# The low parts and sums of the second feed-forward projection: where they are made, in which order, and on which engine

**Profiler page.** How to read it: one execution, slowest core, us unless ns; L and a number is a source line. 1 busy time by engine, 2 the same in 40 slices (tenths; PEclk the granted TensorE clock), 3 DMA queues, 4 the chain that set the end, 5 groups by cost and what they waited for, 6 DMA issues and landing times. The chain is left out here.

```text
span 1331.3 us, 27533 instructions
## 1 busy us (share of the span) xinstructions
PE 1259.7 (95%) x10338; PEld 1176.5 (88%) x10338; DVE 862.4 (65%) x1511; ACT 713.1 (54%) x1363; POOL 842.8 (63%) x729
## 2 busy tenths in 40 slices
PE   6999999999998999799999998988999999997997
PEld 6999999999998899799987555657999999997997
DVE  5448587777767756721646677654877777768466
ACT  5412467667764456411223466643677767754565
POOL 7435348888886688544411454551578888876884
PEclk9999999999999899899999899999999999998999
DMA  5322223433432122335874033031233433422231
GB/s 183 96 96 66 95 64 106 118 96 99 122 100 96 64 96 96 96 96 139 196 162 105 17 99 107 1 88 33 64 96 96 124 99 96 117 82 87 96 96 65
DMA packets 188303, 128.12 MB, mean 96 GB/s; under 512 B 31612, under 2 KB 183220, under 8 KB 188174
## 3 DMA queue, kind: packets, MB, share of 16 engines
q1 hardware_dynamic: 188174, 126.40, 33.4%
HBM read 117.82 MB, written 5.38 MB: 93 GB/s over the span
## 5 line engine op out<-in xcount | busy, mean ns | idle before, releaser
L2497 POOL TENSOR_TENSOR WL<-WR,WH 128x512 fp32r<-128x512 f32 x130 | 174.3, 1371 | 211.6 <-ACT WH L581 211.6
L751 POOL TENSOR_TENSOR WL<-WR,WH 128x512 fp32r<-128x512 f32 x180 | 232.6, 1305 | 29.3 <-ACT WH L743 29.3
L905 PE MATMUL M<-HB,WH 128*128 128x260 f32 x1248 | 231.8, 283 | 3.5 <-DVE TA L958 2.1
L510 PE MATMUL PG<-H,WH 128*128 128x260 f32 x1312 | 216.8, 287 | 5.3 <-POOL WL L2497 3.3
L751 POOL TENSOR_TENSOR WL<-WLR,WH 128x512 fp32r<-128x512 f32 x124 | 160.5, 1315 | 58.6 <-ACT WH L743 58.5
L905 PEld LDWEIGHTS M<-HB,WH 128*128 128x128 f32 x1248 | 192.0, 188 | 5.4 <-POOL WL L751 3.2
L510 PEld LDWEIGHTS PG<-H,WH 128*128 128x128 f32 x1312 | 180.9, 190 | 7.2 <-POOL WL L2497 3.4
L905 PE MATMUL PG<-G,WH 128*128 128x260 f32 x768 | 180.7, 284 | 0.0
L905 PE MATMUL M<-HB,WL 128*128 128x260 f32 x624 | 175.7, 282 | 0.0
L1636 POOL TENSOR_SCALAR PB<-PB,ST,GT 128x512 f32<-128x512 f32 (+3 forms) x128 | 80.6, 640 | 127.8 <-DVE ST L2094 127.4
L905 PE MATMUL PG<-FB,WL 128*128 128x260 f32 x560 | 158.4, 283 | 0.0
(11 more groups left out here) (327 smaller groups left out, 2918.9 us busy)
## 6 DMA issues: line engine op xcount, KB each, us to landing
WR<-in_w_ffn_in SPq DMA_DIRECT2D x88, 512.0 KB, 5.1
WR<-in_w_in SPq DMA_DIRECT2D x32, 512.0 KB, 4.6
WR<-in_w_ffn_out SPq DMA_DIRECT2D x32, 512.0 KB, 4.5
WR<-in_w_ffn_out SPq DMA_DIRECT2D x16, 384.0 KB, 3.8
WR<-in_w_in SPq DMA_DIRECT2D x18, 256.0 KB, 4.3
WR<-in_w_out SPq DMA_DIRECT2D x8, 512.0 KB, 4.1
PST<-in_cache_kv SPq DMA_DIRECT2D x32, 128.0 KB, 2.1
WR<-in_w_out SPq DMA_DIRECT2D x16, 256.0 KB, 5.5
```

Of the source, the lines that this page charges most:

```text
L510: mm = pe.matmul(PG[:, par, hf, 0:HALF], w, x, start=(first and at_k == 0 and n == 0), stop=(last and at_k == nk - 1 and n == 2))
L751: u_lo.on(pool.tensor_tensor(four(home(WL, sg, op)), src, four(home(WH, sg, op)).bitcast(F32), ALU.subtract))
L905: mm = pe.matmul(bank, w[:, q * P:(q + 1) * P], x_part(sg, p, other, n, q), start=op in ("A11", "S1", "S2") and q == 0 and n == 0 and w is wh,
L2497: low = pool.tensor_tensor(WL[:, b, cols], WR[:, b, cols], WH[:, b, cols].bitcast(F32), ALU.subtract)
```

**Timings so far.**

| stretch, us from the start | length | TensorE busy | VectorE | ScalarE | GpSimd | granted clock |
|---|---|---|---|---|---|---|
| 418.3 to 465.3 | 47.0 | 38.58 | 37.11 | 19.86 | 29.57 | 0.89 |
| 516 to 562 | 46.0 | 36.27 | 34.60 | 24.42 | 30.97 | 0.89 |
| 1188 to 1236.5 | 48.5 | 38.86 | 37.12 | 19.88 | 29.39 | 0.89 |

**Task.**

```python
def swiglu(x, w_in, w_out):
    a, b = jnp.split(x @ w_in, 2, axis=-1)
    return (jax.nn.silu(a) * b) @ w_out

    xp = xp + swiglu(rmsnorm(xp, norm_ffn[layer]), w_ffn_in[layer], w_ffn_out[layer])
```

**Modification.** All sums T1 to T4 are now made at the gate (`g_low`), for the last four hidden tiles in `late`. Their high and low parts are made from there straight into their places (`high`, `even_low`, `odd_low`): six of the eight groups' low parts on VectorE, two on GpSimd. The drains stand in the order of the tiles. In the blocks, the low part of the weight quarter A22 moves from GpSimd to VectorE (`low22`). The adding up of the next norm's squares moves from VectorE to GpSimd (`add_square`), and `h_low` makes the norm's low parts one to a step, the last four behind the blocks. `x_part` (not shown) follows the new places.

```diff
@@ -139,12 +139,12 @@
         lo = list(hi)
         for p in range(n):
             hi += [(p, "S3"), (p, "S2")] * (p > 0) + [(p, "A22")]
-            lo += [(p, "S2"), (p, "S3")] * (p > 0) + [(p, "A22")]
+            lo += [(p, "S2"), (p, "S3")] * (p > 0) + [(p, "A22")] * (skip == 0)
             for q in (hi, lo):
                 q += [(p + 1, "A11")] * (p + 1 < n) + [(p, "S4")]
                 q += [(p + 1, "S1"), (p + 1, "A12")] * (p + 1 < n)
         self.lo_seq = lo
-        self.hi_no, self.lo_no = ({x: 7 * base + k + 1 for k, x in enumerate(y)} for y in (hi, lo))
+        self.hi_no, self.lo_no = ({x: n0 + k + 1 for k, x in enumerate(y)} for n0, y in ((7 * base, hi), (low0, lo)))
         self.prod_no = {x: 5 * base + k + 1 for k, x in enumerate([y for y in self.pe_seq if y[1] not in ("A12", "S4")])}
         self.sum_no = {(p, o): 4 * (base + p) + k + 1 for p in range(n) for k, o in enumerate(("S1", "S3", "S2", "S4"))}
...
+        def low22(dve, sg, p):
+
+            dve.wait_ge(u_hi.sem, sg.hi_no[p, "A22"])
+            d_lo.on(dve.tensor_tensor(four(home(WL, sg, "A22")), four(M[:, 1, :]), four(home(WH, sg, "A22")).bitcast(F32),
+                                      ALU.subtract))
...
 
             for p, op in sg.pe_seq:
-                pe.wait_ge(u_lo.sem, sg.lo_no[p, op])
+                if down and op == "A22":
+                    pe.wait_ge(d_lo.sem, NB * l + p + 1)
...
@@ -1009,22 +1024,21 @@
                 t_gate.on(dve.tensor_tensor(dst, both(p), halves(TB[:, :]), ALU.mult))
 
             def g_low(p):
-                src = both(p) if p < LATE else halves(GR[:, p, 1, :])
-                dve.wait_ge(a_ghi.sem, KF * l + p + 1)
+                src = both(p)
+                dve.wait_ge(a_ghi.sem, (KF - 2) * l + p + 1)
                 dve.wait_ge(t_gate.sem, t_gate.now)
                 if p < KA:
                     g_ready.on(dve.tensor_tensor(halves(G[:, p, 1, :]), src, halves(G[:, p, 0, :].bitcast(F32)), ALU.subtract))
                 elif p % 2 == 0:
-                    vec.on(dve.tensor_tensor(GR[:, p, 0, RIGHT], GR[:, p, 1, RIGHT], src[:, 0, :], ALU.subtract))
-                    if p >= LATE:
-                        dve.wait_ge(vec.sem, vec.now)
-                    g_ready.on(dve.tensor_tensor(G[:, p, 1, LEFT], src[:, 0, :], G[:, p, 0, LEFT].bitcast(F32), ALU.subtract))
+                    g_ready.on(dve.tensor_tensor(GR[:, p, 0, RIGHT], GR[:, p, 1, RIGHT], src[:, 0, :], ALU.subtract))
                 else:
-                    far = GR[:, p - 1, 1, RIGHT]
-                    t_raw.on(dve.tensor_tensor(far, src[:, 1, :], far, ALU.subtract))
-                    if p >= LATE:
-                        dve.wait_ge(t_raw.sem, t_raw.now)
-                    g_ready.on(dve.tensor_tensor(halves(G[:, p, 1, :]), src, halves(G[:, p, 0, :].bitcast(F32)), ALU.subtract))
+                    e = p - 1
+                    dve.wait_ge(g_ready.sem, g_ready.now)
+                    vec.on(dve.tensor_tensor(GR[:, e, 0, LEFT], src[:, 1, :], GR[:, e, 0, RIGHT], ALU.subtract))
+                    vec.on(dve.tensor_tensor(GR[:, e, 1, RIGHT], src[:, 1, :], GR[:, e, 1, RIGHT], ALU.subtract))
+                    dve.wait_ge(vec.sem, vec.now)
+                    t_raw.on(dve.tensor_tensor(GR[:, p, 0, LEFT], src[:, 0, :], GR[:, e, 0, LEFT], ALU.subtract))
+                    g_ready.on(dve.tensor_tensor(G[:, p, 1, RIGHT], src[:, 1, :], G[:, p, 0, RIGHT].bitcast(F32), ALU.subtract))
 
             for p in range(KF + 1):
                 if p:
@@ -1050,9 +1064,6 @@
                     dve_sum(dve, sg, p + 1, "S3")
                 if p == 2:
                     acc_ok.on(dve.memset(ACC[:, :], 0.0))
-            for p in range(LATE, KF):
...
@@ -1066,15 +1077,16 @@
                 a_silu.on(act.activation(both(p), both(p), ACT.Silu))
 
             def g_high(p):
-                src = both(p) if p < LATE else halves(GR[:, p, 1, :])
+                src = both(p)
                 act.wait_ge(t_gate.sem, KF * l + p + 1)
                 plain(act)
-                if p < KA or p % 2:
+                if p < KA:
                     a_ghi.on(act.activation(halves(G[:, p, 0, :]), src, ACT.Copy))
-                    return
-                if p < LATE:
-                    act.activation(GR[:, p, 1, RIGHT], src[:, 1, :], ACT.Copy)
-                a_ghi.on(act.activation(G[:, p, 0, LEFT], src[:, 0, :], ACT.Copy))
+                elif p % 2 == 0:
+                    a_ghi.on(act.activation(halves(GR[:, p, 1, :]), src, ACT.Copy))
+                else:
+                    act.activation(GR[:, p, 1, LEFT], src[:, 0, :], ACT.Copy)
+                    a_ghi.on(act.activation(G[:, p, 0, RIGHT], src[:, 1, :], ACT.Copy))
 
             for p in range(KF):
...
@@ -1121,64 +1131,70 @@
             pool.wait_ge(piece_lo.sem, piece_lo.n)
             pool.sem_inc(w_split.sem, 1)
 
+        def even_low(eng, done, c, q):
+
+            e = down_pair(c, q)
+            if c == 0:
+                done.on(eng.tensor_tensor(fours(G, e), fours(GR, e), HB[:, 0:4, q, :].bitcast(F32), ALU.subtract))
+            else:
+                eng.tensor_tensor(G[:, e, :, RIGHT], GR[:, e, :, RIGHT], FB[:, 0:2, q, :].bitcast(F32), ALU.subtract)
+                eng.tensor_tensor(G[:, e, 0, LEFT], GR[:, e, 0, LEFT], FB[:, 2, q, :].bitcast(F32), ALU.subtract)
+                done.on(eng.tensor_tensor(G[:, e, 1, LEFT], GR[:, e, 1, LEFT], BL[:, q, :].bitcast(F32), ALU.subtract))
+
+        def odd_low(eng, done, c, q):
+
+            o, h = down_pair(c, q) + 1, 4 + 2 * c
+            done.on(eng.tensor_tensor(G[:, o, :, LEFT], GR[:, o, :, LEFT], HB[:, h:h + 2, q, :].bitcast(F32), ALU.subtract))
+
+        def fours(x, e):
+
+            return x[:, e, :, :].rearrange("p n (h c) -> p (n h) c", h=2)
+
         def dve_down(dve, l):
 
             sg, name = DOWN[l], f"down{l}"
             u2, u3, low_left, high_right = block_sums(dve, sg)
 
-            def banks(c, q):
-                return 2 if c or q % 2 else 0
-
-            def turn24(c, q):
-                e, m = down_pair(c, q), banks(c, q)
-                t2, t4 = M[:, m, 0:HALF], M[:, m + 1, 0:HALF]
-                if c or q > 1:
-                    dve.wait_ge(tb_ok.sem, 8 * l + (q - 1 if c == 0 else 4 + q))
-                dve.wait_ge(t_raw.sem, 8 * l + 4 * c + q + 1)
-                dve.wait_ge(g_ready.sem, G0[name] + e + 2)
-                for n, (dst, high, low, less) in enumerate(((t2, G[:, e + 1, 0, RIGHT], G[:, e + 1, 1, RIGHT], GR[:, e, 0, RIGHT]),
-                                                            (t4, G[:, e + 1, 0, LEFT], G[:, e + 1, 1, LEFT], t2))):
-                    if n:
-                        dve.wait_ge(vec.sem, vec.now)
-                    vec.on(dve.tensor_tensor(dst, high.bitcast(F32), less, ALU.subtract))
-                    dve.wait_ge(vec.sem, vec.now)
-                    (t_sum if n else vec).on(dve.tensor_tensor(dst, dst, low.bitcast(F32), ALU.add))
-
-            def low24(c, q):
-                m, near = banks(c, q), down_pair(0, q)
-                dve.wait_ge(tb_hi.sem, 8 * l + 4 * c + q + 1)
-                if c == 0:
-                    tb_ok.on(dve.tensor_tensor(HB[:, 6:8, q, :], M[:, m:m + 2, 0:HALF], HB[:, 2:4, q, :].bitcast(F32), ALU.subtract))
-                else:
-                    dve.tensor_tensor(FB[:, 2, q, :], M[:, m, 0:HALF], G[:, near, 0, RIGHT].bitcast(F32), ALU.subtract)
-                    tb_ok.on(dve.tensor_tensor(BL[:, q, :], M[:, m + 1, 0:HALF], G[:, near, 1, RIGHT].bitcast(F32), ALU.subtract))
+            def late(q):
+
+                e = down_pair(1, q)
+                o = e + 1
+                dve.wait_ge(tile_done.sem, U0[name])
+                dve.wait_ge(t_gate.sem, t_gate.now)
+                g_ready.on(dve.tensor_tensor(GR[:, e, 0, RIGHT], GR[:, e, 1, RIGHT], GR[:, e, 1, LEFT], ALU.subtract))
+                dve.wait_ge(g_ready.sem, g_ready.now)
+                vec.on(dve.tensor_tensor(GR[:, e, 0, LEFT], GR[:, o, 1, RIGHT], GR[:, e, 0, RIGHT], ALU.subtract))
+                vec.on(dve.tensor_tensor(GR[:, e, 1, RIGHT], GR[:, o, 1, RIGHT], GR[:, e, 1, RIGHT], ALU.subtract))
+                dve.wait_ge(vec.sem, vec.now)
+                t_raw.on(dve.tensor_tensor(GR[:, o, 0, LEFT], GR[:, o, 1, LEFT], GR[:, e, 0, LEFT], ALU.subtract))
+                dve.wait_ge(a_ghi.sem, (KF - 2) * l + LATE + q - 1)
+                g_ready.on(dve.tensor_tensor(G[:, o, 1, RIGHT], GR[:, o, 1, RIGHT], G[:, o, 0, RIGHT].bitcast(F32), ALU.subtract))
+
+            def low(c, q):
+                e, n = down_pair(c, q), 8 * l + 4 * c + q
+                dve.wait_ge(t_hi.sem, 2 * n + 1)
+                even_low(dve, tb_ok, c, q)
+                dve.wait_ge(t_hi.sem, 2 * n + 2)
+                odd_low(dve, tb_ok, c, q)
 
             def drain(m):
                 u = U0[name] + m
                 dve.wait_ge(tile_done.sem, u + 1)
```

(183 more changed lines are left out.)

**Outcome.** Faster: a run takes 0.53% less time than it did.

The kernel takes 1324.86 us (median of five runs, 1323.08 to 1327.16) against 1331.95 before: a ratio of 0.9947, with a 95% interval of 0.9929 to 0.9965. It is faster, but by 7 us and not by the 24 forecast. The profiled execution took 1325.67 us, its span 1323.9.

The account below looks back on a forecast made before the run. TensorE bounds the kernel, held up by VectorE's queue where the change acts. 26 us gained (16 in the prologues, about 10 in the last three blocks) and 2 lost gave 1308 us, between 1297 and 1321.

Parts of the forecast that it names:

- The plain tiles: Prologues of both second projections: sums taken out and drains earlier give back 16 of 24.5 us lost.
- the lump: Prologues: about 26 new VectorE low parts, slowed beside GpSimd, stand before the last drains; so only 16 of 24.5 us credited.
- Layer 0's last blocks: Last three blocks, layer 0: norm's products one to a step and squares on GpSimd give back about 10 of 12.5 us.
- GpSimd's price of a square: At the end: the last square runs on GpSimd in 1.3 us instead of 0.69, costing 1 us.
- The small terms: Losses: up to 1 us in the first projections from odd tiles' longer low parts, 1 us at the end.

**Why the prediction was wrong.**

The forecast was 1308 us, 24 less than before; measured are 1324.86, 7 less. The direction was right, and so were most mechanisms, but two terms of the sum fell short and one was missing.

**The main cause.** The change took away the waits it was aimed at and put two others in their place, each made by where an instruction stands in an engine's fixed list. In the eight plain tiles that each second projection begins with, VectorE's new low parts and late sums run 1.5 to 3.6 times slower beside GpSimd, and two of the drains, which free TensorE's PSUM banks, stood behind them: 1.65 and 4.40 us of waiting per layer, with slow matmuls after the second. With only the drains moved forward in the list the kernel took 1310.06 us. In the last three of the eight blocks that follow, the next norm's squares, which had moved to GpSimd, stood between two low parts of weight sums (S4 of one block, S1 of the next) that TensorE needs one after the other: 1.75 us of waiting in two steps of each layer. With only the squares moved into GpSimd's idle time it took 1314.76 us. With both moves it took 1300.76, 24.1 us less than the changed kernel (21.6, measured from the kernel before in the same sitting).

**The plain tiles: 16 us credited, 8.2 came.** The forecast saw that the new low parts on VectorE have all their operands in SBUF and slow down beside GpSimd, and cut the gain from 24.5 to 16 us for it. The slowdown was as large as it said (1.37 to 1.53 us for 260 columns, 0.43 alone). But it was charged as one lump against the last drains, and not laid out drain by drain. What counts is when each drain comes against the tile that needs its bank: the third drain came at 437.17 and the fourth at 446.12, both behind a run of slow instructions, while the fourth tile's result had long been ready. With GpSimd all but taken out of this stretch (most of three weight slots' low parts left out) the same list took the plain tiles from 43.8 and 43.5 to 34.47 us; with the drains moved forward and the instructions still slow, to 35.84. The step that failed here is the lump: the loss needs both the slow instructions and drains behind them.

The Trainium skill, page "SBUF — State Buffer", section "SBUF: two separate sides", says that VectorE, when it has two inputs in SBUF, and GpSimd share a port pair that one of them holds for a whole instruction. VectorE's side agrees here: 260 columns took 1.53 us, its own 0.43 and most of one GpSimd instruction of 1.27 to 1.30, and instructions with an operand in PSUM kept their 0.44 and 0.68 us. GpSimd's side agrees in one place: its 260 columns took 1.80 us from 437.80, just after VectorE had begun 1040 columns that took their own 1.23, and 0.75 at 462.69, where VectorE had no such instruction. In another it is less plain: three of its instructions took 4.30 us beside three such VectorE instructions and 3.79 without, while three holds of 0.43 us would add 1.3; the records here do not settle that.

**Layer 0's last blocks: 10 us credited, 7.6 came.** That VectorE's norm products and squares made TensorE wait was right: with the squares gone from VectorE and the products one to a step, the 9.7 us of waits for its sum vanished. The eight blocks went from 94.61 to 86.96 us. What is missing is the new wait for GpSimd, 5.1 us in four pieces; with the squares moved out of its way the blocks took 81.90, which is 12.7 less than before, about the 12.5 that the forecast had counted as lost there.

**Layer 1's blocks: no term in the forecast, 7.2 us lost.** TensorE had waited only 0.5 us there before, so the forecast looked for nothing there. But the same new order on GpSimd runs in both layers, and here it had nothing to replace: 81.22 us became 88.47. The step that failed is the one that took the squares on GpSimd as a price to be paid only at the very end. GpSimd's price of a square was forecast well enough (1.3 us; two took 2.77), and per step the work fitted: it gave up one low part of 1.3 us and stood idle for 3.66 us. It is the place that did not fit. With 2.77 us of squares ahead of it S1's low part kept TensorE waiting 1.75 us, so by this estimate it had had about one microsecond to spare. With the squares moved ahead of S4's low part the blocks took 81.85 us.

**A wait that the forecast did not read from the diff.** The low part of the weight quarter A22, which moved to VectorE, reads ScalarE's copy in PSUM, so ScalarE's next copy into that bank has to wait for it: 1.62 us in an undisturbed step, where the same two copies had run through before. By itself it cost little: with the squares' move alone the wait was there still, and the blocks took 81.90 and 81.85 us. But it had used up the time to spare: with the low part reading the weights instead, the wait at S1 fell from 1.75 to 0.32 us and the kernel took 1317.50 us.

**The small terms** were about right: 0.3 us up to the first plain tile where 1 us for both layers was allowed, and 1.4 us at the end where 1 us was forecast. There the last square on GpSimd took 1.28 us instead of 0.69 and TensorE waited 2.08 us instead of 1.46; the rest was not forecast, slow matmuls behind that wait (ten took 1.97 us instead of 1.18, at a granted clock of 0.52 instead of 1.00).

The sum with the measured terms: 8.2 and 7.6 us gained, 0.5 between the layers; 7.2, 1.4 and 0.3 lost; together 7.4 us, the difference of the two spans.

**What to carry to other kernels.**

When work moves to an engine with time to spare, sum its load per step, but then lay it out in the engine's list: an instruction costs time if what stands behind it is needed sooner than the instruction lasts, however idle the engine is elsewhere in the step. Put instructions that free a buffer for the bottleneck engine (here the drains) ahead of long or contended work, as early as their inputs exist. Look at every stage that runs the same code, also those that lose nothing before the change: they can only lose.

**What the runs showed of the hardware.**

The granted clock of TensorE fell in layer 1's blocks behind waits that left it alone in layer 0's. Windows of the kernel after: stretch and its length in us; busy us (and instructions) of TensorE's matmuls, its weight loads, VectorE, ScalarE and GpSimd; granted clock; DMA share and GB/s.

```profile
446.00:453.00 7.00, 6.05 (x29) 6.08 (x30) 5.21 (x11) 3.34 (x7) 2.92 (x1) 0.53 0.45 150
...
524.00:532.00 8.00, 5.47 (x43) 5.06 (x43) 3.51 (x8) 3.09 (x6) 7.02 (x6) 1.00 0.00 1
...
1286.80:1289.00 2.20, 2.19 (x10) 2.19 (x11) 0.00 (x0) 0.00 (x0) 2.20 (x2) 0.53 0.00 0
...
1299.00:1302.00 3.00, 2.90 (x14) 2.60 (x14) 0.00 (x0) 0.76 (x2) 3.00 (x4) 0.52 0.03 8
```

After the wait of 4.40 us the clock was near the lower of its two levels (1.2 instead of 2.4 GHz) for some microseconds, as after the 6.40 us waits before. In layer 0's blocks two waits (1.75 and 0.79 us) left it at 1.00, while in layer 1 similar waits (1.75 and 0.45, later 1.73) were followed by 0.53 and 0.52. So layer 1's blocks lost 7.2 us with 3.9 us of waits. Little of that is the clock's doing: with the drains moved forward it stayed at 1.00 through the blocks of both layers, and layer 1's still took 87.75 us instead of 88.47, with 5.8 us of waits for GpSimd instead of 3.9. Slow matmuls had stood in for part of the waiting. With GpSimd out of the plain tiles the clock fell in layer 0's blocks as well (0.86 from 528 to 540 us). Which of several like waits pulls the clock down was not tried. With the drains moved forward, no wait in the plain tiles was over 1 us, and they too ran at 1.00 throughout.
